# Expert rows weighted when they leave PSUM and summed in memory by adding scatters

**Profile.** One profiled execution on the slowest core, in us unless ns is written; L12 is line 12 of the kernel. 1 busy time (PEld: TensorE's weight loads), 2 busy tenths in 40 slices (PEclk: granted clock), 3 DMA queues, 4 the chain that ended last, 5 costly groups with the idle time before them and its releaser, 6 DMA issues.

```text
span 477.3 us, 5118 instructions
## 1 busy us (share of the span) xinstructions
PE 431.7 (90%) x1824; PEld 280.4 (59%) x1824; DVE 313.1 (66%) x485; ACT 215.8 (45%) x360; POOL 107.4 (22%) x129
## 2 busy tenths in 40 slices
PE   5999999999999999999999999999999999998000
PEld 2444674477664544446687776777777777775000
DVE  3699969485403576776484166788778777783287
ACT  3121470151966810114211146788678777783151
POOL 7870000370065200000007410222332223211000
PEclk9999999999999999999999999999999999999655
DMA  8992007505993511110720249999999999611463
GB/s 271 381 359 81 0 2 109 126 22 153 409 420 137 214 56 44 44 44 12 297 90 0 36 145 426 408 421 419 406 373 368 377 396 356 247 52 43 150 251 149
DMA packets 37319, 98.95 MB, mean 207 GB/s; under 512 B 16976, under 2 KB 22688, under 8 KB 30624
## 3 DMA queue, kind: packets, MB, share of 16 engines
q1 hardware_dynamic: 28512, 88.45, 49.6%
q0 software_dynamic: 5088, 8.49, 5.0%
q10 hardware_dynamic: 3696, 1.71, 1.4%
HBM read 91.18 MB, written 14.17 MB: 221 GB/s over the span
## 4 chain that ended last, share of the span: by engine, by line
PE 73%; DVE 14%; DMA 5%; ACT 4%; issue 2%; SPq 1%; POOLq 0%; DVEq 0%; ACTq 0%
PE bank L1017 11%; PE bank L1189 9%; PE bank L858 6%; PE bank L1163 5%; PE bank L1168 4%; PE bank L1172 4%; PE bank L1176 4%; PE bank L1090 3%; PE bank L1092 3%; PE bank L1091 3%; DMA region_b<-in_ssm_par 3%; PE bank L1104 3%; PE bank L1147 3%; ACT region_a L632 2%; PE bank L874 2%
## 5 line engine op out<-in xcount | busy, mean ns | idle before, releaser
L1017 PE MATMUL bank<-region_b,region_e 128*128 128x512 f32 x128 | 58.3, 601 | 0.6 <-DVE region_f L1480 0.6
L858 PE MATMUL bank<-region_e,region_a 128*128 128x512 f32 x128 | 56.0, 595 | 0.0
L858 PEld LDWEIGHTS bank<-region_e,region_a 128*128 128x128 f32 x128 | 24.0, 190 | 29.7 <-issue 28.7
L1017 PEld LDWEIGHTS bank<-region_b,region_e 128*128 128x128 f32 x128 | 23.2, 190 | 25.0 <-issue 23.6
L1168 PE MATMUL bank<-gate_up_upper,tokens_upper 128*128 128x512 f32 x96 | 36.2, 459 | 0.0
L1172 PE MATMUL bank<-gate_up_upper,tokens_lower 128*128 128x512 f32 x96 | 29.8, 392 | 0.0
L1631 DVE TENSOR_TENSOR gate_up_lower<-region_a,gate_up_upper 128x1024 fp32r<-128x1024 f32 x24 | 28.0, 1221 | 2.4 <-ACT gate_up_upper L781 2.4
L517 POOL DMA_INDIRECT slot_scratch<-io_t,slot_i x8 | 8.5, 1058 | 93.4 <-issue 93.4
L530 POOL DMA_INDIRECT expert_scratch<-region_g,inv_t x8 | 11.4, 1429 | 78.4 <-ACT region_g L806 78.4
L865 PE MATMUL bank<-region_e,region_a 128*128 128x512 f32 x48 | 22.3, 627 | 5.0 <-DMA region_a<-in_w_in 5.0
L1090 PE MATMUL bank<-ple_gate_upper,hidden_upper 128*128 128x512 f32 x64 | 26.5, 415 | 0.0
(11 more groups left out here) (310 smaller groups left out, 936.4 us busy)
## 6 DMA issues: line engine op xcount, KB each, us to landing
region_a<-in_w_exp_gate SPq DMA_DIRECT2D x8, 1024.0 KB, 9.0
region_a<-in_w_exp_up SPq DMA_DIRECT2D x8, 1024.0 KB, 17.5
region_a<-in_w_exp_down SPq DMA_DIRECT2D x8, 1024.0 KB, 17.6
region_a<-in_w_in SPq DMA_DIRECT2D x3, 1536.0 KB, 17.8
region_b<-in_w_out SPq DMA_DIRECT2D x1, 4096.0 KB, 14.4
region_b<-in_w_exp_gate SPq DMA_DIRECT2D x4, 1024.0 KB, 9.5
region_b<-in_w_exp_up SPq DMA_DIRECT2D x4, 1024.0 KB, 17.5
region_b<-in_w_exp_down SPq DMA_DIRECT2D x4, 1024.0 KB, 17.3
```

The lines of the kernel that those rows point to most:

```text
L858: last = mm(bank[bank_i][:], w[:, k, m * P:(m + 1) * P], xT[:, k, :], start=(k == 0), stop=(k == KD - 1))
L1017: last = mm(bank[WO_AT[half][group]][:], hdT[:, k, t * P:(t + 1) * P], w_o[:, k, half * 512:half * 512 + 512], start=(i == 0), stop=(i == ...
```

**Old kernel.**

- time, median of 3 (lowest to highest): 479.05 us (478.69 to 479.23)
- the profiled execution's own time: 479.01 us
- its span in the profile: 477.3 us
- TensorE matmuls (PE) busy: 431.7 us, 90%
- VectorE (DVE) busy: 313.1 us, 66%
- ScalarE (ACT) busy: 215.8 us, 45%
- GpSimd (POOL) busy: 107.4 us, 22%
- moved by DMA: 98.95 MB
- last down products end (L1197): 441.8 us
- last VectorE instruction ends (L1711): 474.2 us
- reloads of `expert_scratch`, 8 of 512 KB, issue to landing, median: 8.5 us
- gathers of `h` (L525), issue to landing, median: 10.7 us

**Computes.**

```python
def moe(h, combine, w_gate, w_up, w_down):
    out = jnp.zeros_like(h)
    for e in range(N_EXPERTS):
        a = jax.nn.silu(h @ w_gate[e]) * (h @ w_up[e])
        out = out + combine[..., e:e + 1].astype(h.dtype) * (a @ w_down[e])
    return out
...
        combine = route(h, w_router, router_bias)
        ffn = moe(h, combine, w_exp_gate[i], w_exp_up[i], w_exp_down[i])
        ple = jax.nn.sigmoid(h @ w_ple_gate[i]) * (p[i] @ w_ple_proj[i])
        x = layer_norm(DN_ALPHA * h + ffn + ple, ln2_g[i], ln2_b[i])
```

**Change tried.** Slots now carry a pair, the token's number and its weight; each expert's rows are multiplied by the weight as they are copied from PSUM, and the scatters add into `expert_scratch`, which has one row for each token and is zeroed early. Each scatter waits for the one before it to land. One reload for each tile of tokens and one VectorE pass take the place of two. The last down products are formed of parts, into other banks, and each half signals by itself.

```diff
@@ sync
             sp.wait_ge(S["const_set"], 1)
+            for t in range(NT):
+                sp.dma_start(ye_d[t * P:(t + 1) * P, :], RH[:, 3072:3072 + D]).then_inc(S["ye_zero"], 16)
+            sp.wait_ge(S["ye_zero"], 16 * NT)
...
             sp.wait_ge(S["moe_done"], 1)
-            yv = ye_d.rearrange("(t p k) d -> t k p d", p=P, k=2)
             for t in range(NT):
-                for k in range(2):
-                    sp.dma_start(RA[:, (2 * t + k) * D:(2 * t + k + 1) * D], yv[t, k]).then_inc(S[f"yk{k}_in{t}"], 16)
+                sp.dma_start(RA[:, t * D:(t + 1) * D], ye_d[t * P:(t + 1) * P, :]).then_inc(S[f"y_in{t}"], 16)
@@ gpsimd
             def scatter(idx, src, signal):
                 gp.indirect_dma_start(out=ye_d, out_offset=bass.IndirectOffsetOnAxis(ap=idx, axis=0),
-                                      in_=src, in_offset=None,
-                                      bounds_check=2 * T - 1, oob_is_err=False).then_inc(S[signal], 16)
+                                      in_=src, in_offset=None, compute_op=ALU.add,
+                                      bounds_check=T - 1, oob_is_err=False).then_inc(S[signal], 16)
...
             for e in range(NE):
                 if e + 4 < NE:
                     gp.wait_ge(S["pe_hgT"], e + 1)
-                    gather(hg[:, e % 4, :], tok_t[:, e + 4:e + 5], f"hg_in{e % 4}")
-                gp.wait_ge(S["ye_evac"], 2 * e + 2)
-                scatter(inv_t[:, e:e + 1], y_e[e % 4], f"ye_out{e % 4}")
+                    gather(hg[:, e % 4, :], inv_i[:, e + 4, 0:1], f"hg_in{e % 4}")
+                if e == NE - 1:
+                    gp.wait_ge(S["ye_last"], 1)
+                    gp.wait_ge(S["ye_evac"], 2 * e + 1)
+                else:
+                    gp.wait_ge(S["ye_evac"], 2 * e + 2)
+                if e >= 1:
+                    gp.wait_ge(S[f"ye_out{(e - 1) % 4}"], 16 * ((e - 1) // 4 + 1))
+                scatter(inv_i[:, e, 0:1], y_e[e % 4], f"ye_out{e % 4}")
@@ scalar
             def expert(e, b, loads, last=False):
                 r = b % 2
+                if last:
+                    ac.wait_ge(S[f"e_in{b}"], 48 * loads)
+                    ac.wait_ge(S["pe_dn"], NE - 3)
+                    a.activation(dn_hi_last[:], ebuf[b][:, 4096:6144], ACT.Copy).then_inc(S["dn_hi_set"], 1)
...
                 for half in halves:
-                    a.activation(y_e[b][:, half * 512:half * 512 + 512], bank[B_DN[half]][:], ACT.Copy).then_inc(S["ye_evac"], 1)
+                    a.activation(y_e[b][:, half * 512:half * 512 + 512], bank[B_DN[half]][:], ACT.Copy,
+                                 scale=inv_w[:, e, 1:2]).then_inc(S["ye_evac"], 1)
...
-            y_copy(NE - 1, (1,))
+            ac.wait_ge(S["pe_dn"], NE + 1)
+            ac.wait_ge(S["ye_out3"], 16 * (NE // 4 - 1))
+            a.activation(y_e[3][:, 512:1024], bank[B_TOK[1]][:], ACT.Copy, scale=inv_w[:, NE - 1, 1:2]).then_inc(S["ye_evac"], 1)
@@ tensor
-            def down_split(b, r):
-                w_hi, w_lo = dn_hi, dn_lo[b]
+            def down_split(b, r, w_hi=dn_hi, banks=B_DN, signal=None):
+                w_lo = dn_lo[b]
                 for half in range(2):
-                    terms = [(k, x, w) for k in range(2) for x, w in ((act_hi, w_hi), (act_hi, w_lo), (act_lo, w_hi))]
+                    terms = [(k, x, w) for x, w in ((act_hi, w_hi), (act_hi, w_lo), (act_lo, w_hi)) for k in range(2)]
                     for i, (k, x, w) in enumerate(terms):
-                        last = mm(bank[B_DN[half]][:], x[r][:, k * P:(k + 1) * P], w[:, k * D + half * 512:k * D + half * 512 + 512],
+                        if signal is not None and half == 0 and i == 4:
+                            pe.wait_ge(S["aT_evac"], NE)
+                        last = mm(bank[banks[half]][:], x[r][:, k * P:(k + 1) * P], w[:, k * D + half * 512:k * D + half * 512 + 512],
                                   start=(i == 0), stop=(i == len(terms) - 1))
+                    if signal is not None:
+                        last.then_inc(S[signal], 1)
                 return last
...
             pe.wait_ge(S["aT_hi"], NE)
-            pe.wait_ge(S["ye_evac"], 2 * NE - 2)
-            down(3, 1).then_inc(S["pe_dn"], 1)
+            pe.wait_ge(S["dn_lo_set"], NE)
+            down_split(3, 1, dn_hi_last, B_TOK, "pe_dn")
@@ vector
             for k in range(2):
-                link(tt(wgt[:, k, :], wgt[:, k, :], wsum, ALU.mult))
+                link(tt(pair_w[:, :, k, 1], wgt[:, k, :], wsum, ALU.mult))
+            link(v.tensor_copy(pair_i[:, :, 0], io_t[:]))
...
-            dv.wait_ge(S["inv_back"], 16)
-            ts(tok_t[:], inv_t[:], 1, None, ALU.arith_shift_right).then_inc(S["tok_ready"], 1)
...
-                for k in range(2):
-                    dv.wait_ge(S[f"yk{k}_in{t}"], 16)
-                    yk = RA[:, (2 * t + k) * D:(2 * t + k + 1) * D]
-                    link(stt(xh[:, t, :], yk, wgt[:, k, t:t + 1], xh[:, t, :], ALU.mult, ALU.add,
-                             accum_out=ln_st[:, t, 0:1] if k == 1 else None))
+                dv.wait_ge(S[f"y_in{t}"], 16)
+                link(stt(xh[:, t, :], RA[:, t * D:(t + 1) * D], 1.0, xh[:, t, :], ALU.mult, ALU.add, accum_out=ln_st[:, t, 0:1]))
                 ts(ln_mv[:, t, 0:1], ln_st[:, t, 0:1], -1.0 / D, None, ALU.mult).then_inc(S["z2_ready"], 1)
```

More of the change, by code:

```diff
@@ L222, in trunk @@
         gu_lo = [over(f"gate_up_lower{b}", 2 * KD * DE, E0[b]) for b in range(4)]
+        dn_hi_last = over("down_upper_last", 2048, A0)
         dn_lo = [over(f"down_lower{b}", 2 * D, E0[b] + 4 * 4096) for b in range(4)]
@@ L237, in trunk @@
         h_d = dram("h_scratch", (T, D))
-        inv_d = dram("slot_scratch", (SLOT_TILES * P, 1), I32)
-        ye_d = dram("expert_scratch", (2 * T, D))
+        inv_d = dram("slot_scratch", (SLOT_TILES * P, 2), I32)
+        ye_d = dram("expert_scratch", (T, D))
         dt_, expo, ang, turns, angr, sinf, sinh = (
@@ L251, in trunk @@
         io_t = sb("io_t", [P, 2 * NT], I32)
-        pad_t = sb("pad_t", [P, SLOT_TILES], I32)
+        pad_t = sb("pad_t", [P, 2 * SLOT_TILES], I32)
         slot_i = sb("slot_i", [P, 2 * NT], I32)
-        inv_t = sb("inv_t", [P, SLOT_TILES], I32)
-        tok_t = sb("tok_t", [P, SLOT_TILES], I32)
-        cur_t = sb("cur_t", [P, 2], I32)
+        pair_i = RH[:, 7168:7168 + 4 * NT].bitcast(I32).rearrange("p (t o) -> p t o", o=2)
+        inv_i = RH[:, 7200:7200 + 2 * SLOT_TILES].bitcast(I32).rearrange("p (e o) -> p e o", o=2)
+        pair_w = RH[:, 7168:7168 + 4 * NT].rearrange("p (t k o) -> p t k o", k=2, o=2)
+        inv_w = RH[:, 7200:7200 + 2 * SLOT_TILES].rearrange("p (e o) -> p e o", o=2)
+        cur_t = sb("cur_t", [P, 1], I32)
+        cur_w = sb("cur_w", [P, 1])
         over_i = sb("over_i", [1, 8], I32)
@@ L269, in trunk @@
             "pe_glu s_read s_max p_exp p_norm pt_evac pv_evac sq_done sq_added pe_sq rms_sqrt x_scaled wo_read pe_wo "
-            "ang trig rt_by_token sel_ready gu_hi_set gu_lo_set z_ready ln_sqrt h_ready pe_hT hT_evac h_out0 h_out1 h_out2 h_out3 pe_rt sig_rt pe_cnt slots_ready inv_set inv_put "
-            "inv_back tok_ready ple_hi_set ple_lo_set pe_pg pe_pp ple_sig ple_done "
+            "ang trig rt_by_token sel_ready gu_hi_set gu_lo_set z_ready ln_sqrt h_ready pe_hT hT_evac h_out0 h_out1 h_out2 h_out3 pe_rt sig_rt pe_cnt slots_ready inv_put "
+            "inv_back over_ready ye_zero ple_hi_set ple_lo_set pe_pg pe_pp ple_sig ple_done "
             "e_in0 e_in1 e_in2 e_in3 hg_in0 hg_in1 hg_in2 hg_in3 ye_out0 ye_out1 ye_out2 ye_out3 pe_hgT hgT_evac pe_gu silu_done a_ready "
-            "pe_aT aT_evac pe_dn ye_evac moe_done "
+            "pe_aT aT_evac pe_dn ye_evac ye_last moe_done "
             "o_col o_in o_hg o_t o_te o_gu o_si o_a o_at o_ae o_dn o_ye o_out o_round aT_hi dn_hi_set dn_lo_set "
-            "yk0_in0 yk0_in1 yk0_in2 yk0_in3 yk1_in0 yk1_in1 yk1_in2 yk1_in3 z2_ready ln2_sqrt ln2_in rs2_ready var2_done xhat_done o_dve out_st").split()}
+            "y_in0 y_in1 y_in2 y_in3 z2_ready ln2_sqrt ln2_in rs2_ready var2_done xhat_done o_dve out_st").split()}
         block = ctx.enter_context(nc.Block())
@@ L382, in _ @@
             sp.dma_start(ebuf[3][:, 4096:6144], ed_v[NE - 1]).then_inc(S["e_in3"], 16)
-            sp.wait_ge(S["tok_ready"], 1)
+            sp.wait_ge(S["over_ready"], 1)
             n_over = sp.value_load(over_i[0:1, 0:1], min_val=0, max_val=OVER)
-            sp.wait_ge(S["pe_dn"], NE)
+            sp.wait_ge(S["pe_dn"], NE + 1)
             with sp.If(n_over > 0):
@@ L431, in _ @@
             link(g.memset(m0, 0.0))
-            link(g.iota(io_t[:].rearrange("p (t k) -> p t k", k=2), pattern=[[2 * P, NT], [1, 2]], base=0, channel_multiplier=2))
-            link(g.iota(pad_t[:], pattern=[[0, SLOT_TILES]], base=PAD, channel_multiplier=0))
+            link(g.iota(io_t[:].rearrange("p (t k) -> p t k", k=2), pattern=[[P, NT], [0, 2]], base=0, channel_multiplier=1))
```

(52 more changed lines are left out.)

**Effect.** Change in run time: +3.0%.

The change makes the kernel slower: 493.38 us (median of 4, 493.2 to 493.96) against 478.87 us for the kernel before, run beside it. The ratio is 1.0303, with a 95% interval of 1.029 to 1.0315. The profiled execution took 493.96 us and spans 492.2 us.

A forecast was written before the change was run, and what follows sets the result against it. TensorE was taken to bound the expert loop, 9.71 us per expert, unchanged; at the end scatter 16 lands 1.4 us later, but VectorE ends at 470.3 instead of 474.2: minus 3.9 us, 475.1 us, 8 in 10 between 471.5 and 481.5.

The forecast's parts named there:

- no stall of TensorE: Expert loop: adds landing 1 or 2 us later make scatters lag a few microseconds, but TensorE, 9.71 us per expert, never waits.
- The strongest way to the other side: Loop: adds land 3 us or more later, iterations lag 2 to 4 us, TensorE stalls, about 488 us; slower had chance 0.23.
- The wait of each scatter for the one before: Expert loop: a scatter starts only once the previous landed; about 1 us to spare per expert, any lag later caught up.
- An adding scatter lands in 4.5 us at the end: Kernel's end: scatter 16 starts near 443.4, takes 4.5 us against 3.2 plain, and lands 1.4 us later than before.
- The last down products in parts: Kernel's end: products take 2.77 instead of 3.69 us and start about 1 us earlier; gain lost waiting for scatter 15.
- Reload and norm: Kernel's end: first tile 3.4 us after reload issue, then 18.4 us of VectorE work, ending at 470.3 instead of 474.2.
- Zeroing and the early part: Early in the kernel: zeroing 2 MB should hide in an idle queue.

**Why the prediction was wrong.**

The prediction was 475.1 us, faster; the kernel takes 493.4 us, slower. The main cause is the add in the scatters: with plain scatters in the changed kernel it took 472.12 us, and with adding scatters alone in the kernel before it took 496.3 us against 478.83. The profiled span grew by 14.9 us: the expert loop took 15.4 us more (up to the last transposes of activations, its last work on TensorE), the way from there to the first reload of `expert_scratch` 5.6 us more, and the reload and the norm 6.1 us less.

**The loop: "no stall of TensorE". This step failed.** The prediction looked at an adding scatter as one that lands later, and asked whether GpSimd could afford the delay. That delay was sized well: median landing went from 8.7 to 10.0 us, 1.3 us. What was not asked is what an adding scatter takes from the other transfers: that term stood at nothing, and it is the main cause. The trace before had the figures for the room that was left. These are packets, MB and share of the 16 DMA engines for the weights' queue (q1) and the software queue (q0) between 282.4 and 436 us:

```profile
q1 hardware_dynamic: 6336, 45.09, 73.1%
q0 software_dynamic: 3600, 6.59, 11.2%
```

In that stretch the weights took 73.1% of the engines' 153.6 us for 45.09 MB, 2.49 us for each MB, or 7.8 us for an expert's 3.15 MB; 25 gathers and scatters took 11.2%, 0.69 us each. So an expert cost the DMA engines 7.8 + 0.7 + 0.7 = 9.2 us, and TensorE 9.71 us: half a microsecond was to spare. After the last weight load, between 439 and 462 us, a plain scatter took 0.74 us of the engines (6.4% of 23 us for two) and an adding one 1.76 us (22.9% for three):

```profile
q0 software_dynamic: 288, 0.57, 6.4%
```

```profile
q0 software_dynamic: 432, 0.74, 22.9%
```

These are the software queue's packets, MB and share, before and after. With 0.8 (whole span) to 1.0 us more for each scatter an expert costs the engines an estimated 10.0 to 10.3 us, which is over 9.71. The changed kernel between 340 and 410 us bears that out:

```profile
q1 hardware_dynamic: 2732, 19.86, 75.2%
q0 software_dynamic: 1745, 3.15, 17.4%
```

By the same working, an expert's weights and its gather and scatter took 8.3 + 2.0 = 10.3 us of the engines there, and 8.0 + 1.3 = 9.3 us in the kernel before (79.5% for 21.94 MB, 14.5% for 2,181 packets). Two thirds of the increase is the software queue; the rest is weights that moved a little slower beside it.

Weights became the limit, and the measured period is 11.4 us (loads of down weights issued at 351.31 and, five experts on, at 408.46), a microsecond above what the engines need. The trace puts that down to the buffers: the next load of down weights is issued only when down products have freed a buffer, so the engines are 0.93 busy at 340 to 410 us and not full. From one such load to the next that hangs on it, three experts later, pass the landing (22 to 25 us) and 10.5 us of work, together 33 to 35 us, which is 11.4 us for each of three experts. By the same sum TensorE stays ahead only while a load lands within an estimated 3 x 9.71 - 10.5 = 18.6 us; in the kernel before the median was 17.6 and the longest 19.1. This last step is read from the trace; no run changed the buffers or their semaphores by themselves. That the weights carry the loss is shown by a run with a sixth of the weight bytes left out: the waits for them, 29.2 us, were gone.

The Trainium skill, page "DMA: Bandwidth & Descriptors", section "Issuing engines are not separate DMA queues", says that transfers started by the scalar, sync and gpsimd engines all run on the same 16 DMA engines and interleave. The trace agrees: scatters on GpSimd's queue moved the landing of SyncE's weight loads from 17.6 to 21.5 us.

**The strongest way to the other side: gathers come late, 488 us.** The direction and nearly the size were right, but by luck, since the mechanism was not. Scatters were to land 3 us or more later and landed 1.3 us later, and TensorE in the changed kernel has no wait for gathers. The mechanism exists, though: with a quarter of the gate and up weights left out TensorE waited for gathers and the loop ended 4.6 us late.

**The wait of each scatter for the one before: free with plain scatters.** Right: with that wait alone added to the kernel before it measured 479.06 against 478.83 us.

**An adding scatter lands in 4.5 us at the end.** Mis-sized: 6.1 us, against 3.2 plain. Three of them stand in a row, each waiting for the one before, since scatter 14 starts late in the loop's wake (the chain of waits, start us, us, what):

```profile
447.41 6.41 DMA expert_scratch<-region_g,region_h
...
454.63 6.14 DMA expert_scratch<-region_b,region_h
...
461.60 6.13 DMA expert_scratch<-region_b,region_h
468.07 3.66 DMA region_a<-expert_scratch
```

The first reload is issued 16.2 us after the last transposes; before it was 10.5, with plain scatters in the changed kernel 9.9. So the end costs 5.6 us where the prediction had 1.4.

**The last down products in parts: rows ready about 2 us sooner.** Nearly right, 1.7 us, and worth little. The changed kernel had the last rows in their buffer 4.2 us after the last transposes, before the change it was 5.95; the products took 3.0 us, not 2.77. But scatter 16 had to wait for scatter 15 to land: even with plain scatters in the changed kernel it started at 442.82 against 443.27 before.

**Reload and norm: from the first reload on 5.3 us less (3.9 net of the 1.4), with 18.4 us of VectorE's work from the first tile.** The mechanism was right and the size a little low: the gain from reload issue to the end is 6.1 us. The first tile is there 3.8 us after issue, where 3.4 was assumed, and from then VectorE needs 17.3 us (471.84 to 489.13). A pass takes 1.22 us, where it was 1.28, which explains about 0.2 of the 1.1 us; the rest is not traced. With plain scatters the changed kernel takes the same 24.1 us from the first reload to its end, and is 6.7 us faster than the kernel before in all.

**Zeroing and the early part: free.** Right: both kernels start the first expert at about 282.3 us.

**What to carry to other kernels.**

Before putting work on a transfer that is off the critical path, add up what each period of the loop asks of the DMA engines, by queue (share times stretch, over the number of transfers), and compare it with the period of the engine that bounds it. Here 9.2 of 9.71 us were taken, and one microsecond more made the weights the limit, although the scatter itself had 4 buffers of slack. Look then at how long a load may take before its wait reaches the bounding engine: here the median load was within a microsecond of that, so a small delay of each was enough. A sum made in memory by the transfers saves reloads and vector passes where the engines have room; beside this stream of weights at 370 to 420 GB/s it did not.

**What the runs showed of the hardware.**

- An indirect scatter that adds took about 2.4 times the DMA engines' time of a plain one with the same 144 packets (1.76 against 0.74 us of all 16), and landed in 6.1 instead of 3.2 us with no weights beside it. The Trainium skill, "DMA: Bandwidth & Descriptors", section "SDMA does more than copy", places an elementwise add inline in the data stream of the DMA engines. Whether the time goes to that unit or to reading the destination isn't separated by these runs; the bytes that the profile counts are the same with and without the add in the changed kernel, for the queue (8.52 MB) and in memory (89.10 MB read, 16.28 MB written).
- GpSimd's own issue of a scatter took longer too: mostly 1.57 us in the changed kernel, where with plain scatters it took 0.96 to 1.26 us; and mostly 2.01 us with adds in the kernel before, where it had been 1.43 us.
